# One projection of a Hyena branch computed in pieces between the steps of its long convolution

### What is the reference?

```python
shift1, scale1, gate1, shift2, scale2, gate2 = split(silu(cond) @ w_ada + b_ada, 6)   # blocks 0 to 5
h = x * (1 + scale1) + shift1
proj = h @ w_in                               # q | kv | k_rope | Hyena x0, x1, v | gates A, B
u = short_conv3(proj[hyena])                  # three taps per channel, and a bias
x0, x1, v = split(u, 3)                       # 1024 channels each
z = x1 * v
kernel = implicit_filter(L)                   # small MLP, window, normalised by the sum of magnitudes
y = fft_long_conv(z, kernel) + z * hy_skip
hy = x0 * y
merged = sigmoid(gA) * (attn @ w_o_mla) + sigmoid(gB) * (hy @ w_o_hy)
x = layer_norm(ALPHA * x + gate1 * (merged @ w_out))
h = x * (1 + scale2) + shift2
x = layer_norm(ALPHA * x + gate2 * expert_choice_ffn(h))
```

### What does the change do?

The x0 part leaves the Hyena projections: its four slots stand behind the x1 and v slots in the stream, and its eight blocks are computed into bank 7 in pieces of 8 or 16 matmuls, placed where the convolution's next step follows on work of another engine. The convolution uses the other seven banks; the z transforms go by frequency block, so that the products can start on the first block. z times skip plus the convolution's result is kept in z's place, and x0 is multiplied in afterwards; the gates begin without waiting for that product, which the first `o` step waits for. The filter's window is loaded earlier. Modulation block 5 is summed last, in gate steps 6 and 7, instead of among the Hyena projections; its sum over partitions stands at the start of the output projection.

```diff
-ADA_ORDER = (0, 1, 2, 5, 3, 4)
-HY_ADA = (1, 1, 2, 1, 1, 2, 2, 1, 1, 2, 2, 0)
-GATE_ADA = (3, 3, 2, 3, 3, 2, 0, 0)
+HY_ADA = (2, 1, 1, 1, 1, 1, 1, 0)
+GATE_ADA = (3, 3, 2, 3, 3, 2, 4, 4)
...
-        for i, part in enumerate((1, 2, 0)):
+        for i, part in enumerate((1, 2)):
             out.append(("hy", part, c))
-            out += [rest.pop(0) for _ in range(HY_ADA[3 * c + i])]
+            out += [rest.pop(0) for _ in range(HY_ADA[2 * c + i])]
+    out += [("x0", 0, c) for c in range(4)]
...
+            pool.dma_start(window, consts["window"][:, :, 0:512]).then_inc(ld_w3, 16)
             load_w3(0, ld_w3)
...
+            def x0_more(count):
+
+                for _ in range(count):
+                    i, k = divmod(x0_at[0], KD)
+                    n = stream.index(("x0", 0, i // 2))
+                    if k == 0:
+                        if i % 2 == 0:
+                            arrive(n)
+                        if i:
+                            pe.wait_ge(S["x0_done"], i)
+                    mm = pe.matmul(ps[7][:, 0:NT], slot(n, KD, 256)[:, k, i % 2 * P:(i % 2 + 1) * P], hT[:, k, :],
+                                   start=(k == 0), stop=(k == KD - 1))
+                    if k == KD - 1 and i % 2:
+                        release(mm, n)
+                    elif k == KD - 1:
+                        mm.then_inc(S["x0_ps"], 1)
+                    x0_at[0] += 1
+
             def hyena():
 
-                pe.wait_ge(S["hy_done"], 12)
+                pe.wait_ge(S["av_done"], H)
+                x0_more(KD)
+                pe.wait_ge(S["hy_done"], 8)
...
-                        for i in range(2 if lat else 1):
+                        for i in range(nf):
                             kp += 1
+                            x0_more(8)
                             pe.wait_ge(S["kab_done"], kp)
...
-                        for cs in range(2):
-                            for fb in range(nf):
-                                bank = banks[cs * nf + fb]
+                        pe.wait_ge(S["kn_done"], 2 * c + (1 if lat else 2))
+                        for fb in range(nf):
+                            for cs in range(2):
+                                if fb == nf - 1 and cs:
+                                    pe.wait_ge(S["kf_done"], 2 * c + (1 if lat else 2))
+                                bank = ps[2 * fb + cs] if lat else ps[2 - 2 * cs]
                                 for pb in range(nf):
                                     mm = pe.matmul(bank[:, :], fwd(cs, pb, fb), z_tok[:, lat + pb, :],
                                                    start=(pb == 0), stop=(pb == nf - 1))
-                        mm.then_inc(S["zf_ps"], 1)
-
-                        pe.wait_ge(S["kf_done"], 2 * c + (1 if lat else 2))
+                            mm.then_inc(S["zf_ps"], 1)
+
+                        x0_more(8)
                         pe.wait_ge(S["pq_done"], 3 * c + (2 if lat else 3))
...
+                    x0_more(8)
+                x0_more(KD)
 
             def gates():
 
-                pe.wait_ge(S["hyT_done"], 8)
-                pe.wait_ge(S["av_done"], H)
                 for b in range(8):
                     if b in (3, 6):
-                        ada_sum(3 + b // 3, 2)
+                        ada_sum(2 + b // 3, 2)
...
                     if b:
                         pe.wait_ge(S["mrg_done"], 2 * b)
+                    else:
+                        pe.wait_ge(S["hyT_done"], 8)
...
                 if tile == 0 and cb == 0:
+                    ada_sum(5, 2)
                     pe.wait_ge(S["mrg_done"], 16)
...
+            def x0_mid(i):
+                if i % 2:
+                    through(act, stream.index(("x0", 0, i // 2)))
+                else:
+                    act.wait_ge(S["x0_ps"], i // 2 + 1)
+                act.activation(x0T[:, i, :], ps[7][:, 0:NT], ACT.Identity, bias=sb_[:, i:i + 1],
+                               scale=sw[:, 1, i:i + 1]).then_inc(S["x0_mid"], 1)
...
+            def x0_conv(i):
+
+                dve.wait_ge(S["x0_mid"], i + 1)
+                neighbours(x0T[:, i, :], ps[7], i)
+                dve.sem_inc(S["x0_done"], 1)
+
+            def x0_times_y(i):
+
+                link(dve.tensor_tensor(x0T[:, i, :], x0T[:, i, :], zT[:, i, :], ALU.mult))
+                dve.sem_inc(S["hyT_done"], 1)
```

More of the change, by code:

```diff
@@ L56, in front_stream @@
     out += [("q", 0, 0), ("q", 1, 0), ("kv", 0, 0), ("kr", 0, 0), ("uq", 0, 0), ("uq", 1, 0), ("ukv", 0, 0)]
-    rest = [("ada", m, k) for m in ADA_ORDER[2:] for k in range(8)]
+    rest = [("ada", m, k) for m in (2, 3, 4, 5) for k in range(8)]
     for c in range(4):
-        for i, part in enumerate((1, 2, 0)):
+        for i, part in enumerate((1, 2)):
             out.append(("hy", part, c))
-            out += [rest.pop(0) for _ in range(HY_ADA[3 * c + i])]
+            out += [rest.pop(0) for _ in range(HY_ADA[2 * c + i])]
+    out += [("x0", 0, c) for c in range(4)]
     for b in range(8):
@@ L235, in build @@
                  "sc_ps nb_done exp_done prob_done pT_ps pT_done av_ps av_done "
-                 "hy_mid hy_done zt_ps zt_done kp_ps kab_done kn_ps kn_done kf_ps kf_done zf_ps pq_done "
-                 "yT_ps hyT_done gate_ps sig_done mrg_done wo_done var_done std_done "
+                 "hy_mid hy_done x0_ps x0_mid x0_done zt_ps zt_done kp_ps kab_done kn_ps kn_done kf_ps kf_done zf_ps pq_done "
+                 "yT_ps y_done hyT_done gate_ps sig_done mrg_done wo_done var_done std_done "
                  "h2_done h2T_ps h2T_a h2T_d part_ps part_done sel_done lg_ps lmx_done lexp_done aff_done affT_ps affc_done place_done placeT_ps res_done "
@@ L316, in _ @@
                     dst, src = slot(n, 2, D), w_ukv_v
-                elif kind == "hy":
+                elif kind in ("hy", "x0"):
                     c0 = hy_col(a, b)
@@ L419, in _ @@
             store_stage(0, 3, 64)
-            load_bada(5)
-            store_stage(3, 4, 128)
             load_bada(3)
-            pool.wait_ge(S["hy_done"], 12)
-            pool.dma_start(window, consts["window"][:, :, 0:512]).then_inc(ld_w3, 16)
             pool.wait_ge(S["kab_done"], 3)
@@ L433, in _ @@
                         .then_inc(ld_lnr, 16)
+            pool.wait_ge(S["ada_rows"], 4)
+            load_bada(4)
             pool.wait_ge(S["ada_rows"], 5)
-            load_bada(4)
-            pool.wait_ge(S["ada_rows"], 6)
             for g in range(4):
@@ L439, in _ @@
                 pool.dma_start(mods_dram[2, :, g * 512:(g + 1) * 512], g_row[32 * g:32 * g + 2, :]).then_inc(st_mods, 16)
-            pool.wait_ge(st_mods, 256)
+            load_bada(5)
             pool.wait_ge(S["mrg_done"], 16)
+            pool.wait_ge(st_mods, 192)
             pool.dma_start(acc[:, 0, :], t["x_prompt"][0]).then_inc(ld_x2, 16)
             pool.dma_start(gate1[:, 0, :], row(mods_dram[0, 0], P)).then_inc(ld_g1, 16)
+            pool.wait_ge(S["ada_ps"], 4)
             pool.dma_start(acc[:, 1:3, :], t["x_sample"][0].rearrange("(a p) n -> p a n", p=P)).then_inc(ld_x2b, 16)
-            pool.memset(w_router.rearrange("p a b -> p (a b)"), 0.0).then_inc(gp, 1)
             for j in range(2):
                 pool.dma_start(mod_c[:, j, :], row(mods_dram[1 + j, 0], P)).then_inc(ld_modc, 16)
+            store_stage(3, 6, 256)
+            pool.memset(w_router.rearrange("p a b -> p (a b)"), 0.0).then_inc(gp, 1)
             pool.wait_ge(gp, 1)
@@ L491, in ada_sum @@
                 pe.wait_ge(S["sum_done"], i - 1)
-                sums = sums_hy if i < 4 else sums_gate
+                sums = sums_hy if i == 2 else sums_gate
                 for c in range(2):
@@ L598, in attention @@
                     attend(h)
+            x0_at = [0]
+            def x0_more(count):
[14 more added lines that the diff above has]
+                    x0_at[0] += 1
             def hyena():
-                pe.wait_ge(S["hy_done"], 12)
+                pe.wait_ge(S["av_done"], H)
+                x0_more(KD)
+                pe.wait_ge(S["hy_done"], 8)
                 pe.wait_ge(ld_dft, 16)
-                pe.wait_ge(S["ada_rows"], 4)
+                pe.wait_ge(S["ada_rows"], 3)
                 pe.wait_ge(S["ones_done"], 1)
-                kp = kn = kf = 0
+                kp = 0
                 for c in range(2):
                     if c:
-                        pe.wait_ge(S["hyT_done"], 4)
                         pe.wait_ge(S["pq_done"], 3)
@@ L616, in hyena @@
                     pe.wait_ge((ld_w3, ld_w3b)[c], 48)
+                    if c:
+                        pe.wait_ge(S["y_done"], 4)
                     for lat in (1, 0):
+                        nf = 2 if lat else 1
                         for i, pb in enumerate((1, 2) if lat else (0,)):
@@ L624, in hyena @@
                             mm.then_inc(S["kp_ps"], 1)
-                        for i in range(2 if lat else 1):
+                        for i in range(nf):
                             kp += 1
```

(82 more changed lines are left out.)

### What does the profiler show before the change?

How to read it: one execution, slowest core, us unless ns; L and a number is a source line. 1 busy time by engine, 2 the same in 40 slices (tenths; PEclk the granted TensorE clock), 3 DMA queues, 4 the chain that set the end, 5 groups by cost and what they waited for, 6 DMA issues and landing times.

```text
span 2455.5 us, 18767 instructions
## 1 busy us (share of the span) xinstructions
PE 2185.1 (89%) x8278; PEld 1088.7 (44%) x8278; DVE 795.1 (32%) x1095; ACT 123.6 (5%) x256; POOL 55.5 (2%) x99
## 2 busy tenths in 40 slices
PE   4798889997668999999999979999999999988885
PEld 1274455554334555555544444333333333332331
DVE  2110347785436445342002341112111211111126
ACT  0102210000000000000000010000000000000000
POOL 1100000000000000000000000000000000000000
PEclk9899999998768999999999979999999999999997
DMA  9942036665001564565259938999999999999992
GB/s 397 381 137 72 0 129 239 243 231 191 17 0 35 206 205 172 206 205 172 103 225 391 327 139 355 428 428 427 428 428 427 428 428 427 428 428 428 428 428 112
DMA packets 156273, 667.79 MB, mean 272 GB/s; under 512 B 9504, under 2 KB 89460, under 8 KB 116897
## 3 DMA queue, kind: packets, MB, share of 16 engines
q1 hardware_dynamic: 150544, 644.37, 66.3%
q0 software_dynamic: 5232, 19.09, 2.0%
q10 hardware_dynamic: 416, 3.15, 0.3%
HBM read 663.20 MB, written 3.38 MB: 271 GB/s over the span
## 4 chain that ended last, share of the span: by engine, by line
PE 71%; DMA 16%; DVE 11%; issue 1%; ACT 0%; DVEq 0%; ACTq 0%
PE ps L685 14%; DMA ring<-in_w_up_dram 13%; PE ps L991 10%; PE ps L874 9%; PE ps L840 8%; PE ps L714 7%; PE ps L698 7%; DVE arena L1597 5%; DMA ring<-in_w_ada_dram 2%; PE ps L928 2%; PE ps L784 1%; PE ps L785 1%; PE ps L641 1%; PE ps L967 1%; PE ps L786 1%; PE ps L937 1%
## 5 line engine op out<-in xcount | busy, mean ns | idle before, releaser
L840 PE MATMUL ps<-ring,arena 128*64 128x512 f32 (+1 forms) x2048 | 456.6, 597 | 56.6 <-DMA ring<-in_w_up_dram 51.3
L685 PE MATMUL ps<-arena,ring 128*128 128x384 f32 x1024 | 334.4, 489 | 6.2 <-DVEq L1424 6.2
L840 PEld LDWEIGHTS ps<-ring,arena 128*64 128x64 f32 (+1 forms) x2048 | 142.0, 137 | 366.1 <-issue 258.9
L1196 DVE SCALAR_TENSOR_TENSOR arena<-ring,arena 128x2048 f32<-128x2048 f32 x120 | 282.2, 2352 | 47.1 <-DMA ring<-in_w_ada_dram 42.0
L685 PEld LDWEIGHTS ps<-arena,ring 128*128 128x128 f32 x1024 | 195.5, 191 | 144.5 <-DVEq L1424 6.5
L991 PE MATMUL ps<-arena,ring 128*128 128x384 f32 x768 | 248.4, 486 | 0.0
L874 PE MATMUL ps<-ring,arena 128*64 128x512 f32 x1024 | 227.6, 603 | 0.1
L991 PEld LDWEIGHTS ps<-arena,ring 128*128 128x128 f32 x768 | 145.8, 190 | 102.7 <-issue 1.7
L714 PE MATMUL ps<-ring,arena 128*128 128x512 f32 x384 | 166.5, 593 | 3.1 <-DVE arena L1436 3.1
L698 PE MATMUL ps<-arena,ring 128*128 128x384 f32 x512 | 166.4, 486 | 0.0
L1631 DVE TENSOR_TENSOR arena<-ps,arena 128x512 f32<-128x512 f32 x16 | 11.1, 691 | 475.6 <-PE ps L840 475.6
(11 more groups left out here) (274 smaller groups left out, 1346.6 us busy)
## 6 DMA issues: line engine op xcount, KB each, us to landing
ring<-in_w_gate_dram SPq DMA_DIRECT2D x64, 2048.0 KB, 17.9
ring<-in_w_up_dram SPq DMA_DIRECT2D x64, 2048.0 KB, 18.7
ring<-in_w_down_dram SPq DMA_DIRECT2D x64, 2048.0 KB, 24.5
ring<-in_w_ada_dram SPq DMA_DIRECT2D x48, 2048.0 KB, 14.1
ring<-in_w_in_dram SPq DMA_DIRECT2D x31, 2048.0 KB, 10.8
ring<-in_w_out_dram SPq DMA_DIRECT2D x24, 2048.0 KB, 14.3
ring<-in_w_o_mla_dram SPq DMA_DIRECT2D x8, 1024.0 KB, 5.6
ring<-in_w_o_hy_dram SPq DMA_DIRECT2D x8, 1024.0 KB, 8.1
```

What stands on the lines that cost most here:

```text
L685: mm = pe.matmul(ps[j][:, 0:NT], w[:, k, j * P:(j + 1) * P], hT[:, k, :], start=(k == 0), stop=(k == KD - 1))
L840: mm = pe.matmul(ps[j // 4][64 * half:64 * half + m, :], xe_w[g % 2][:, c0:c0 + m], w[:, k4, half * 512:(half + 1) * 512], start=(k == 0), ...
L1196: ins = dve.scalar_tensor_tensor(sums[:, c, :], w[:, j, :], col, sums[:, c, :], ALU.mult, ALU.add)
```

### How fast was the old version?

| what | before |
| --- | --- |
| time, median of 3 runs | 2455.1 us |
| the profiled execution's own time | 2457.26 us |
| its span | 2455.5 us |
| mean granted TensorE clock | 0.948 |
| TensorE busy | 2185.1 us, 89% of the span |
| VectorE busy | 795.1 us, 32% |
| ScalarE busy | 123.6 us, 5% |
| DMA, mean | 272 GB/s |

### Did it help?

Change in run time: -3.2%.

The changed kernel takes 2376.2 us (median of 4 runs, 2374.9 to 2377.69) where the kernel before took 2455.7 beside it: a ratio of 0.9675, 95% interval 0.9663 to 0.9687, so 79.5 us less. The profiled execution's span is 2374.6 us, its granted clock 0.962, and TensorE is busy 2158.1 us.

The account below looks back on a forecast made before the run. TensorE was taken to set the pace. Convolution plus x0 would fall from 255 us to 165 plus 6 for bank 7, about 84 us gained, less 2 for later output weights: 2373 us, 8 times in 10 between 2355 and 2396.

Parts of the forecast that it names:

- The waits that were to be filled: TensorE in the convolution: 25.2 us for the spectra's products, 23.3 for the filter, plus row, window and start waits; about 62 us.
- pieces of 5.2 us are long enough: Convolution: a half x0 block, 5.2 us, matches one filter-block wait (5.0) and about the products' wait (8.3).
- the low clock: Convolution: granted clock 0.72, 0.59 and 0.80 against 1.00 in the gates; about 28 us of TensorE's busy time.
- the clock stays up if the waits are filled: Convolution: with x0 pieces in the waits, the 28 us go, giving 165 us before the bank 7 waits.
- The three stretches that the prediction read: Convolution: TensorE busy 33.2, 29.7 and 32.0 us, at granted clocks 0.72, 0.59 and 0.80.
- 6 us for waits on bank 7: Convolution: VectorE must empty bank 7 between x0 blocks; 6 us added.
- its way to a slower kernel: Convolution: emptying bank 7 makes new waits, clock near 0.66, x0's 82.6 us cost 125; about 2497 us; slower 0.03.
- The convolution's sum: Convolution with x0: 172.6 - 62 - 28 + 82.6 = 165 us, plus 6; before 255 us, so about 84 us go.
- The step that was mis-sized: Modulation block moved into the gates: its work hides there, but the output projection's first weights come later; 2 us taken off.

### Why was the prediction right?

**The main cause.** The kernel got 79.5 us faster (2455.7 to 2376.2) mainly because TensorE's half-block pieces of the x0 projection lie in the waits of the convolution. With everything else of the change kept, but all of x0 computed in one stretch ahead of the convolution, the kernel took 2440.5 us, only 13.9 us less than before; the pieces are worth the other 64 to 66 us. By the traces, x0 and the convolution together took 255.2 us before, 225.0 with x0 ahead, and 158.8 in pieces.

**The waits that were to be filled.** The prediction put TensorE's idle time in the convolution at 62 us. The trace before has 69.2: 25.2 for the products of spectra and 23.3 for the filter, and besides these two 3.9 at its start and the waits below (total us, times, longest).

```profile
PE ps L613 <- DVEq L1424: 6.2, 1, 6.2
PE ps L685 <- DVEq L1424: 6.2, 1, 6.2
PE ps L622 <- DMA arena<-in_window_dram: 4.4, 1, 4.4
```

The second of them stands ahead of the gates, the third is for the window. The first, between the convolution's two halves, is the one that the prediction did not count. The trace after has 3.0 us of waits in all. It was right that pieces of 5.2 us are long enough: no wait for VectorE's filter or product steps is left on TensorE.

**The clock.** The prediction counted 28 us for the low clock, and said that the clock stays up if the waits are filled. The convolution before, in one stretch:

```profile
583.00:756.00 173.00, 103.82 (x274) 61.23 (x274) 75.88 (x135) 8.81 (x15) 2.74 (x4) 0.70 0.06 23
```

The granted clock in the convolution went from 0.70 to 0.99, that is, from a mix of its two levels, 1.2 and 2.4 GHz, to almost only the upper one. The convolution's own matmuls took 172.6 - 69.2 = 103.4 us before; with all of x0 ahead and, in the gaps, matmuls whose results nothing reads, they took 70.6, so the clock had cost 32.8 us. The three stretches that the prediction read hold only 94.9 of the 103.4 us. That the clock follows the filling, and not what is computed, was measured: eleven groups of matmuls whose results nothing reads, 57.1 us of them, made the kernel with x0 ahead faster, 2440.5 to 2430.4 us, at a clock of 1.00 in the convolution where it had been 0.79. The Trainium skill, page "TensorE: Matmul & The Clock Gate", section "Loop structure matters more than you think", says that the loop nest decides whether matmuls stay warm, and that copies out of PSUM do no harm as long as the next matmuls follow at once; this trace agrees, with 0.99 against 0.70.

**The new waits.** The prediction added 6 us for waits on bank 7, and its way to a slower kernel was that emptying that bank would turn every filled wait into a new one. The trace has one such wait, 2.4 us, ahead of the last block. That block then took 12.24 us in place of 10.32, so about 4.4 us in all. VectorE's busy time from the projections' end to the gates rose from 75.9 to 86.1 us with the emptying of the bank, and apart from this one wait TensorE did not wait for it.

**The convolution's sum.** For the convolution with all of x0 in it the prediction took the 172.6 us of before, less 62 idle and 28 of low clock, plus 82.6 of x0 and 6 for the bank: 171 us. Measured were 158.8, so 96.4 us went there and not 84. The 12 us are the idle time (69.2 us, not 62), the clock (about 32, not 28) and the bank (4.4, not 6). The rest of the restructuring is in it: with x0 in one stretch ahead it was worth 30.2 us. Of these 9.9 are the clock, which rose from 0.70 to 0.79, and 20.3 are waits: those for the window (4.4), at the start (3.9) and ahead of the gates (6.2) went, the products that start on the first frequency block brought 25.2 us of waits to 18.4, the wait between the halves went from 6.2 to 1.9, and the filter's rose from 23.3 to 28.0. These parts were not taken back one by one, so what each is worth with the pieces in place is not shown.

**The step that was mis-sized.** For the moved modulation block the prediction took off 2 us, because the first output weights would come later. They did, but it cost 16.5 us by the kernel's time (2376.2 us, against 2359.7 with the same 24 modulation slots spread over the first six gate steps), and 19.2 by the stage from the gates' end to the router (204.3 us, against 185.1 before and 185.1 with the slots so spread). VectorE and the DMA did have room for the block in the gates, as predicted, but the four slots behind the last gate step stand in the same ring as the output weights. Before, five of the six ring slots were asked for as output weights while the last two gate steps ran (the sixth when the gates ended, at 1258 us); now one.

```profile
1154.91 103.57 SPq L332 DMA_DIRECT2D ring<-in_w_out_dram  x6
```

From the gates' end on the DMA is full (371 and 389 GB/s) and does not catch up: four slots of 2 MB at 389 GB/s are 8.39 / 0.389 = 21.6 us of transfers. TensorE waited 14.3 us for output weights, and its granted clock was 0.75 in the 27 us in which most of that wait lies: the first 160 records of the output projection took 73.9 us where they took 68.93 before. With the slots spread over the first six gate steps that wait was gone. The predicted time, 2373 us, came as close as it did by luck, since this error (17 us by the stage) and the one in the convolution (12 us) have opposite signs.

**Where the DMA went.** In the changed kernel the GpSimd loads of x, gate and modulation rows start as the gates end and share the engines with the output weights. The DMA queues from 1159 to 1207 us (packets, MB, share of 16 engines); q1 carries what SyncE asks for, here the weights, and q0 what GpSimd asks for:

```profile
q1 hardware_dynamic: 4318, 8.71, 49.8%
q0 software_dynamic: 1456, 9.59, 49.7%
```

The weights get half of the engines there. The Trainium skill, page "DMA: Bandwidth & Descriptors", section "Issuing engines are not separate DMA queues", says that DMAs started by ScalarE, SyncE or GpSimd run on the same 16 engines and interleave; this trace agrees, with shares of 49.8% and 49.7%. The loads alone are not the cause: the two queues moved 8.74 and 9.57 MB in the first 48 us before the change, and 8.73 and 9.59 with the modulation slots moved forward, and in neither does TensorE wait for output weights, since more of those had been asked for earlier.

### What carries over to other kernels?

Where a chain goes back and forth between TensorE and VectorE, look for independent matmul work of about the length of each wait, on a PSUM bank of its own, and cut it to that length. Here the pieces paid twice: against the same kernel with x0 in one stretch ahead, the idle time fell from 48.9 to 3.0 us and the chain's own matmuls from 93.6 to about 71 us. When work is moved to where its engine has room, look also at what it shares there; here four slots late in an in-order ring delayed the loads behind them, and the price, 19.2 us, appeared a stage later, where the DMA had no time to catch up.

### What did the runs show of the hardware that was not expected?

Matmuls whose results nothing reads can make a kernel faster: 57.1 us of them took 10.1 us off the time, since the other matmuls of the stretch went from 93.6 to 70.6 us. And a single wait of 2.44 us was followed by slower matmuls: the x0 block behind it took 12.24 us, where the first block, without a wait ahead of it, took 10.32. The kernel with the modulation slots moved forward shows the same wait (2.4 us) and the same 12.24 us behind it.
